# The memory's norm moved behind its matrix product

**Trace summary.** The page is one execution under the profiler, slowest core; times in us unless marked ns, Lnnn a source line. Parts: engine busy times, 40 slices in busy tenths (PEclk is TensorE's granted clock), DMA queues, the critical chain, the costliest instruction groups (busy, mean ns, idle before and its releaser), DMA issues.

```text
span 2382.6 us, 31373 instructions
## 1 busy us (share of the span) xinstructions
PE 2265.2 (95%) x10156; PEld 1826.7 (77%) x10156; DVE 1217.7 (51%) x2102; ACT 844.8 (35%) x1551; POOL 149.6 (6%) x195
## 2 busy tenths in 40 slices
PE   5798779999899899999999999999999999999999
PEld 4686658887678677777777778888888888887887
DVE  6885567544665744444465656633433333334332
ACT  6433244433234333333344444422222222223221
POOL 0000000001122111111111111000000000000000
PEclk9999889999999999999999999999999999999999
DMA  8664412225643422222222222222222222222443
GB/s 327 242 232 159 174 65 98 98 98 201 236 154 108 148 82 79 76 74 79 71 71 69 73 67 88 84 98 97 97 96 97 96 94 95 96 96 87 148 147 110
DMA packets 74730, 280.39 MB, mean 118 GB/s; under 512 B 8596, under 2 KB 11412, under 8 KB 66208
## 3 DMA queue, kind: packets, MB, share of 16 engines
q1 hardware_dynamic: 68880, 263.59, 32.3%
q0 software_dynamic: 3040, 9.46, 1.1%
q10 hardware_dynamic: 2736, 6.42, 0.7%
HBM read 269.98 MB, written 9.46 MB: 117 GB/s over the span
## 4 chain that ended last, share of the span: by engine, by line
PE 81%; issue 7%; DVE 6%; DVEq 2%; ACT 2%; DMA 1%; ACTq 1%; SPq 0%; POOLq 0%; POOL 0%
PE bank L385 25%; PE bank L387 24%; PE bank L386 24%; DVE w_lo L379 3%; PE bank L467 3%; PE bank L497 2%; PE bank L481 1%; DVEq L374 1%; PE bank L505 1%; ACT w_hi L369 1%; DVE x_lo L1690 1%; DMA w_raw<-stream 0%; DVEq L1605 0%; DMA mem_raw<-mem_features 0%; PE bank L470 0%
## 5 line engine op out<-in xcount | busy, mean ns | idle before, releaser
L385 PE MATMUL bank<-x_hi,w_hi 128*128 128x512 f32 x2896 | 1166.8, 403 | 72.5 <-DVE w_lo L379 41.9
L387 PE MATMUL bank<-x_hi,w_lo 128*128 128x512 f32 x2896 | 1140.7, 394 | 0.0
L386 PE MATMUL bank<-x_lo,w_hi 128*128 128x512 f32 x2896 | 1140.6, 394 | 0.0
L379 DVE TENSOR_TENSOR w_lo<-w_raw,w_hi 128x512 fp32r<-128x512 f32 x692 | 490.2, 708 | 943.4 <-ACT w_hi L369 927.0
L369 ACT ACTIVATE w_hi<-w_raw 128x512 fp32r<-128x512 f32 x692 | 437.2, 632 | 1032.2 <-PE bank L387 920.4
L385 PEld LDWEIGHTS bank<-x_hi,w_hi 128*128 128x128 f32 x2896 | 552.0, 191 | 211.2 <-issue 42.8
L386 PEld LDWEIGHTS bank<-x_lo,w_hi 128*128 128x128 f32 x2896 | 552.4, 191 | 117.4 <-issue 6.3
L387 PEld LDWEIGHTS bank<-x_hi,w_lo 128*128 128x128 f32 x2896 | 551.3, 190 | 118.2
L1334 DVE CUSTOM_DVE_ANT_0 wmod<-wmod,c_rows 128x2048 f32<-128x2048 f32 x48 | 109.7, 2287 | 78.2 <-issue 78.2
L767 POOL TENSOR_TENSOR probs<-probs,rden 128x128 f32<-128x128 f32 (+2 forms) x112 | 79.7, 740 | 550.4 <-DVE rden L654 550.4
L565 ACT ACTIVATE probs<-probs,neg_max 128x128 f32<-128x128 f32 (+2 forms) x112 | 57.9, 517 | 95.5 <-DVE neg_max L642 95.2
(11 more groups left out here) (153 smaller groups left out, 1194.0 us busy)
## 6 DMA issues: line engine op xcount, KB each, us to landing
w_raw<-stream SPq DMA_DIRECT2D x346, 512.0 KB, 3.5
wmod<-w_mod_rows SPq DMA_DIRECT2D x48, 1024.0 KB, 6.6
front_raw<-stream SPq DMA_DIRECT2D x16, 1024.0 KB, 7.4
x<-x_features SPq DMA_DIRECT2D x4, 1024.0 KB, 18.4
x_in<-x_features SPq DMA_DIRECT2D x16, 256.0 KB, 4.7
x_store<-tmp POOLq DMA_DIRECT2D x16, 256.0 KB, 3.0
x_back<-x_store SPq DMA_DIRECT2D x16, 256.0 KB, 4.3
result_features<-result ACTq DMA_DIRECT2D x16, 256.0 KB, 4.1
```

The lines of the kernel that those rows point to most:

```text
L379: nc.vector.tensor_tensor(w_lo[:, q, :], raw_quarter(s), w_hi[:, q, :].bitcast(F32), ALU.subtract).then_inc(lo_ready, 1)
L385: nc.tensor.matmul(bank_ap[:, :tokens], hi, x_hi[:, kx, :], start=start, stop=False)
L386: nc.tensor.matmul(bank_ap[:, :tokens], hi, x_lo[:, kx, :], start=False, stop=False)
L387: return nc.tensor.matmul(bank_ap[:, :tokens], lo, x_hi[:, kx, :], start=False, stop=stop)
```

**Starting point.**

| what | value |
|---|---|
| time, median of 3 runs | 2381.94 us (2381.07 to 2383.51) |
| profiled execution: its own time, its span | 2384.18 us, 2382.6 us |
| TensorE busy in the span | 2265.2 us (95%) |
| VectorE, ScalarE busy in the span | 1217.7 us (51%), 844.8 us (35%) |
| one split of a quarter: high on ScalarE, low on VectorE | 632 ns, 708 ns |
| window 30 to 60 us: TensorE, VectorE, ScalarE busy | 27.95, 24.09, 20.46 of 30 us |
| window 0 to 30 us: TensorE busy | 3.26 of 30 us |
| longest wait of TensorE between 36 and 100 us | 7.0 us, for VectorE's `x_lo` of the front stage |
| first matmul of the front stage | 98.25 us |

**Task.**

```python
def rms_norm_2(x, gain):
    y = x32 * lax.rsqrt(jnp.mean(x32 * x32, axis=-1, keepdims=True) + EPS)
    return y * gain

mkv = rms_norm_2(mem, mem_norm_gain) @ w_mem_kv        # 256 x 2048 @ 2048 x 1024
mk, mv = jnp.split(mkv, 2, axis=-1)
mk = rms_norm_2(mk.reshape(b, mlen, C_HEADS, 128), k_gain)   # per head
# then q . mk, softmax, . mv
```

**Change tried.** The memory is split as it arrives, scaled by its gain (one number per feature) but not by its norm (one number per token). The norm `r_mem` is worked out while the first panels run: the squares on ScalarE come behind the splits, their sums on VectorE behind quarters of panel 0, the sum's matmul ahead of panel 1, the guess and the Newton step within panel 1. Keys: the mean square of a head is multiplied by the square of `r_mem`, and the head's own reciprocal root by `r_mem`. Values: the eviction moves from ScalarE to VectorE and multiplies by `r_mem`. The low parts no longer share memory with the raw memory; they take the place of the squares of `x`, which move to where the raw memory lies.

```diff
 # TensorE
-            pe.wait_ge(mem_summed, 1)
-            nc.tensor.matmul(score[0][:, :MEM], ones[:, :], mem_squares[:, 0, :MEM], ...)
+            def mem_sum():
+                pe.wait_ge(mem_summed, 1)
+                nc.tensor.matmul(score[0][:, :MEM], ones[:, :], mem_squares[:, 0, :MEM], ...)
...
+                if n == 1:
+                    between[0] = mem_sum
 # ScalarE
+            act.wait_ge(cols_loaded, 16)
             for p in range(4):
                 act.wait_ge(mem_loaded[p], 16)
+                for k in range(4 * p, 4 * p + 4):
+                    nc.scalar.activation(memn_hi[:, k, :], mem_raw[:, k, :], ACT.Copy, scale=col("mem_g", k)).then_inc(memn_hi_ready, 1)
+                if p < 3:
+                    split_hi(act, At(p - 3))
+            for p in range(4):
                 nc.scalar.activation(mem_squares[:, p, :], mem_raw[...], ACT.Square).then_inc(mem_square_ready, 1)
-            for q in range(3):
-                split_hi(act, At(q - 3))
-            rstd_guess(act, MEM, At(0))
...
             for n in range(2 * HEADS_C):
                 for s in range(4):
-                    if n == 0 and s < 2:
-                        for k in range(8 * s, 8 * s + 8):
-                            memory_hi(k)
                     split_hi(act, At(4 * n + s))
-                    if n > 0 and s == 0:
+                    if mem_kind(n) == "k" and s == 0:
                         mem_source(n)
+                    if n == 1 and s == 1:
+                        rstd_guess(act, MEM, At(0))
...
-            mem_source(2 * HEADS_C)
 # VectorE
+            def memory_low(k):
+                dve.wait_ge(memn_hi_ready, k + 1)
+                nc.vector.scalar_tensor_tensor(memn_lo[:, k, :], mem_raw[:, k, :], col("mem_g", k), memn_hi[:, k, :].bitcast(F32),
+                                               ALU.mult, ALU.subtract).then_inc(memn_ready, 1)
+            for p in range(4):
+                for k in range(4 * p, 4 * p + 4):
+                    memory_low(k)
+                if p < 3:
+                    split_lo(dve, At(p - 3))
...
+            def mem_norm():
+                rstd_newton(dve, r_mem[:, :], MEM, At(0))
+                nc.vector.tensor_tensor(r_mem_sq[:, :], r_mem[:, :], r_mem[:, :], ALU.mult)
+                dve.drain()
+            def mem_variance(n):
+                dve.wait_ge(misc_full, n + ONE)
+                nc.vector.scalar_tensor_tensor(var[:, :MEM], misc[:, :MEM], 1.0 / P, r_mem_sq[:, :], ALU.mult, ALU.mult)
+                dve.drain().then_inc(misc_free, 1)
+                nc.vector.tensor_scalar(var[:, :MEM], var[:, :MEM], EPS, None, ALU.add).then_inc(var_ready, 1)
+            def mem_values_scaled(n):
+                dve.wait_ge(w_used, 4 * n)
+                dve.wait_ge(misc_full, n - 1 + ONE)
+                nc.vector.tensor_tensor(msrc0[:, :], acc[(n - 1) % 2][:, :MEM], r_mem[:, :], ALU.mult).then_inc(msrc_ready, 1)
+                dve.drain().then_inc(acc_free[(n - 1) % 2], 1)
+            def mem_keys(n):
+                rstd_newton(dve, rs[:, :MEM], MEM, At(n))
+                nc.vector.tensor_tensor(rs[:, :MEM], rs[:, :MEM], r_mem[:, :], ALU.mult)
+                dve.drain()
...
-            for k in range(8):
-                memory_scaled(k)          # 16 such passes and the sums before them are gone from here
...
                     split_lo(dve, At(4 * n + s))
+                    if n == 0 and s == 2:
+                        add_mem_squares()          # 3 passes of 1024
+                    if n == 0 and s == 3:
+                        fold_mem_squares()         # passes of 512 and 256, then mem_summed
+                    if n == 1 and s == 0:
+                        dve.wait_ge(mem_sum_full, 1)
+                        variance(score[0][:, :MEM], MEM, D)
+                    if n == 1 and s == 2:
+                        mem_norm()
+                    if mem_kind(n) == "v" and s == 0:
+                        mem_values_scaled(n)
...
+            mem_values_scaled(2 * HEADS_C)
```

More of the change, by code:

```diff
@@ L249, in program @@
         memn_hi = sb("memn_hi", [P, KT, MEM], F32R, at_x1 + 16 * KB)
-        x_squares = sb("x_squares", [P, 4, 2 * T], F32, at_x1 + 32 * KB)
+        memn_lo = sb("memn_lo", [P, KT, MEM], F32R, at_x1 + 32 * KB)
         mem_raw = sb("mem_raw", [P, KT, MEM], F32, at_x1 + 48 * KB)
-        memn_lo = sb("memn_lo", [P, KT, MEM], F32R, at_x1 + 48 * KB)
+        x_squares = sb("x_squares", [P, 4, 2 * T], F32, at_x1 + 48 * KB)
         mem_plain = sb("mem_plain", [P, 2, MEM], F32, at_w)
@@ L256, in program @@
         r_mem = sb("r_mem", [P, MEM], F32, at_scratch + 3 * KB)
+        r_mem_sq = sb("r_mem_sq", [P, MEM], F32, at_w + 5 * KB)
         q_t = sb("q_t", [P, T], F32, at_x2)
@@ L297, in program @@
         mem_square_ready, mem_summed, mem_sum_full = sem("mem_square_ready"), sem("mem_squares_summed"), sem("mem_sum_full")
-        memn_made, memn_hi_ready, memn_ready = sem("memn_made"), sem("memn_high_ready"), sem("memn_ready")
+        memn_hi_ready, memn_ready = sem("memn_high_ready"), sem("memn_ready")
         mem_plain_ready = sem("mem_plain_ready")
@@ L918, in _ @@
             pe.wait_ge(consts_loaded, 16 * 5)
-            pe.wait_ge(mem_summed, 1)
-            nc.tensor.matmul(score[0][:, :MEM], ones[:, :], mem_squares[:, 0, :MEM], start=True, stop=True).then_inc(mem_sum_full, 1)
+            def mem_sum():
+                pe.wait_ge(mem_summed, 1)
+                nc.tensor.matmul(score[0][:, :MEM], ones[:, :], mem_squares[:, 0, :MEM], start=True, stop=True).then_inc(mem_sum_full, 1)
             def mem_later(n):
@@ L1029, in _ @@
             act.preload_act_table_set("natural_log_exp_and_others")
+            act.wait_ge(cols_loaded, 16)
             for p in range(4):
                 act.wait_ge(mem_loaded[p], 16)
+                for k in range(4 * p, 4 * p + 4):
[3 more added lines that the diff above has]
+            for p in range(4):
                 nc.scalar.activation(mem_squares[:, p, :], mem_raw[:, 4 * p:4 * p + 4, :].rearrange("p k t -> p (k t)"),
                                      ACT.Square).then_inc(mem_square_ready, 1)
-            for q in range(3):
-                split_hi(act, At(q - 3))
-            rstd_guess(act, MEM, At(0))
-            def memory_hi(k):
-                act.wait_ge(memn_made, k + 1)
-                nc.scalar.activation(memn_hi[:, k, :], mem_raw[:, k, :], ACT.Copy).then_inc(memn_hi_ready, 1)
             def mem_source(n):
@@ L1045, in mem_source @@
                 act.wait_ge(misc_full, n - 1 + ONE)
[L1046 to L1051, removed]
+                before = acc[(n - 1) % 2][:, :MEM]
+                nc.scalar.activation(msrc0[:, :], before, ACT.Square).then_inc(msrc_ready, 1)
+                if n > 2:
+                    act.wait_ge(mem_k_ready, n - 2)
+                nc.scalar.activation(mem_plain[:, (n - 1) % 2, :], before, ACT.Copy).then_inc(mem_plain_ready, 1)
                 act.drain().then_inc(acc_free[(n - 1) % 2], 1)
@@ L1063, in square_of_x @@
                 act.wait_ge(x_loaded[p // 2], 16)
+                if p == 0:
+                    act.wait_ge(memn_ready, KT)
                 if p >= 4:
@@ L1344, in mod_biases @@
                                                       cols[:, a + at:a + at + count], ALU.add, ALU.add)
[L1347 to L1364, removed]
             def memory_low(k):
@@ L1368, in memory_low @@
                 dve.wait_ge(memn_hi_ready, k + 1)
-                nc.vector.tensor_tensor(memn_lo[:, k, :], mem_raw[:, k, :], memn_hi[:, k, :].bitcast(F32),
-                                        ALU.subtract).then_inc(memn_ready, 1)
-            for k in range(8):
-                memory_scaled(k)
[L1374 to L1388, removed]
+                nc.vector.scalar_tensor_tensor(memn_lo[:, k, :], mem_raw[:, k, :], col("mem_g", k), memn_hi[:, k, :].bitcast(F32),
+                                               ALU.mult, ALU.subtract).then_inc(memn_ready, 1)
@@ new lines, in _, with add_mem_squares @@
+            for p in range(4):
[3 more added lines that the diff above has]
+                    split_lo(dve, At(p - 3))
+            dve.wait_ge(c_ready, 1)
+            def add_mem_squares():
+                for p in range(1, 4):
+                    dve.wait_ge(mem_square_ready, p + 1)
+                    nc.vector.tensor_tensor(mem_squares[:, 0, :], mem_squares[:, 0, :], mem_squares[:, p, :], ALU.add)
+                    dve.drain()
@@ new lines, in fold_mem_squares @@
+            def fold_mem_squares():
+                for width in (2 * MEM, MEM):
+                    nc.vector.tensor_tensor(mem_squares[:, 0, :width], mem_squares[:, 0, :width],
+                                            mem_squares[:, 0, width:2 * width], ALU.add)
+                    dve.drain()
+                dve.drain().then_inc(mem_summed, 1)
+            def mem_norm():
+                rstd_newton(dve, r_mem[:, :], MEM, At(0))
```

(6 more changed lines are left out.)

**Predicted.** The prediction took VectorE, together with the in-order weight splitting, as the bound. It summed -1.8 us for panel 1's start, +6.9 of added passes and -2 of idle time to about +3: 2385.0 us, range 2379.0 to 2390.0.

**After the run.** The edit hardly moved the run time (+0.22%).

| | before | after |
|---|---|---|
| time, median of 19 runs each | 2381.48 us (2379.25 to 2383.58) | 2386.12 us (2384.10 to 2388.90) |
| ratio after / before | | 1.0022, 95% interval 1.0016 to 1.0028 |
| profiled execution: its own time, its span | 2384.18, 2382.6 us | 2386.80, 2385.2 us |

The change makes the kernel slower by 4.6 us. The page of the kernel after shows nothing of it: the sums of the engines are those of before within 2 us (DVE is VectorE, ACT is ScalarE).

The account below looks back on a forecast made before the run.

Parts of the forecast that it names:

- VectorE is the bound, and what it does later is later at the end: End of the memory stage: VectorE busy 14.25 of 15 us, TensorE waits 7.0 us for it, so its delay reaches the end.
- Panel 1 starts near 38.2 us, so some 1.8 us are won: Panel 1, behind the sum's matmul: starts near 38.2 us, after some six idle us, against near 40 before; gain 1.5 to 2.
- +1.4 for the norm: VectorE, key panels: the late norm with its square adds 1.4 us, part of the 6.9 us of added passes.
- VectorE gets 4.0 us of passes in the key panels and 1.5 in the value panels: VectorE: two added passes in each of four key panels (4.0 us), one in three value panels (1.5), about 0.42 us each.
- Between 30 and 60 us VectorE is idle 5.9 us, which should take up some 2 of the passes: VectorE, 30 to 60 us: idle 5.9 of 30 us, absorbing some 2 us of added passes; no room in value panels.
- The sum.: Whole kernel: -1.8 for the early start, +6.9 of added passes, -2 taken up by idle time, about +3 us.
- The way to the other side: the key panels take up all added passes: Key panels: loads and splits running ahead let them absorb all added passes; 3 us less, 2379; chance 0.15 faster by over 0.2%.

**Why the forecast of a small loss held, and which of its terms were off.**

The forecast was 2385.0 us, some 3 more than before: 1.8 us won at panel 1, 6.9 us of added passes, 2 of them taken up by idle time of VectorE. 2386.12 us was measured.

The main cause: the stage that the change touches runs at VectorE's pace, and the change moves the memory's squares, sums and norm from the head of the stage to a place behind the first splits, where VectorE waits 3.70 us for ScalarE's squares, spends 5 us on the sums, waits 2.86 us for TensorE and 2.30 us for ScalarE, and then adds 5.9 us of VectorE passes that nothing takes up. The early start of the first panel, 8.4 us at its eviction, is spent on the first; the passes make most of the loss. By the ratios the changed kernel took 4.0 us less with its added passes left out alone, 4.5 less with the sum's matmul (and the guess behind it) moved into panel 1 alone, and 9.5 less with the squares and first sums put into the wait for the first weights alone; each of these is known to some 2.6 us.

| kernel | first weights split, us | first head's variance, us | from the variance to the front stage | front stage starts | time against before |
|---|---|---|---|---|---|
| before | 16.89 | 45.03 | 53.22 | 98.25 | |
| changed | 17.60 | 46.72 | 58.64 | 105.36 | 1.0022 |
| changed, norm not applied (added passes out) | 17.28 | 46.41 | 52.71 | 99.12 | 1.0005 |
| changed, sum's matmul after two quarters of panel 1 | 16.46 | 41.61 | 58.66 | 100.27 | 1.0003 |
| changed, squares and first sums in the wait for the first weights | 18.08 | 36.51 | 58.65 | 95.16 | 0.9982 |
| the last, and norm not applied | 17.27 | 35.70 | 52.72 | 88.42 | 0.9958 |

The column from the variance to the front stage splits the five kernels with the change into two groups, 58.65 and 52.7 us, and hangs only on whether the passes are there: they cost 5.9 us. (Without them it is 0.5 us shorter than before, because VectorE's wait right behind the first variance is 0.18 us there and was 0.69.) The first head's variance hangs on where the sums and their matmul stand, and on when the first weights could be split, which differed from one profiled execution to the next. Counted from that split the variance comes after 29.1 us in the changed kernel, with the added passes and without, after 25.2 with the sum's matmul moved, and after 18.4 in the two kernels with the sums in the wait. The two costs, that of the place of the sums and that of the passes, add up: counted from the first split the front stage starts 10.7 us earlier with the sums moved, 5.9 with the passes out, and 16.6 with both.

**VectorE is the bound, and what it does later is later at the end.** Right as to the direction, and roughly as to the size: in the five kernels with the change the front stage starts by +7.1, +0.9, +2.0, -3.1 and -9.8 us against before, and the medians move by +4.6, +0.6, +0.1, -4.8 and -10.2. The front stage waits in every one for VectorE's `x_lo`, the low part of its input.

**Panel 1 starts near 38.2 us, so some 1.8 us are won.** This step failed: the start was right, and 1.7 us were lost. Panel 1 started at 37.74 us, behind the sum's matmul at 37.11 and 5.35 us of idle TensorE (forecast: 36.9 us, some six). But the gain did not reach VectorE. In the changed kernel TensorE's granted clock between 34 and 40 us is 0.50, the 1.2 GHz level. TensorE had idled 3.95 us ahead of the last quarter of panel 0 and took it up at 29.81 us with matmuls 0.12 us apart; from 31.1 us they start 0.21 us apart, and still do at 39.6 us, behind the 5.35 us of idle time ahead of the sum. At 41.4 us, after unbroken work since the sum, they are 0.12 us apart, and the clock is back at 2.4 GHz. By the Trainium skill (TensorE: Matmul & The Clock Gate, "Part 1: The HAM clock gate") an idle TensorE falls to 1.2 GHz and goes back to 2.4 GHz under sustained work; the trace agrees as to the two levels and the rise, while the fall showed some 1.2 us after work had begun again at 29.81 us. In the kernel before, panel 1 ran at the full clock (1.00 between 40 and 50 us, matmuls 0.12 us apart). So in the changed kernel the first quarter of panel 1 came free late: ScalarE split its successor at 40.96 us, after 7.93 us of waiting, and VectorE waited 2.86 us. Only behind that split came the norm's guess, and with a square of `x` it kept ScalarE from the next split and VectorE waiting another 2.30 us. With the norm's 1.5 us on top, the first head's variance came 1.7 us later than before, where the forecast's terms (-1.8 for the start and +1.4 for the norm) gave 0.4 us earlier. This term was off by 2.1 us. That the order of these steps was to blame is shown: with the sum's matmul moved behind two quarters of panel 1, the guess and the sum's variance one split later, and VectorE's passes the same, the variance came 4.0 us earlier counted from the first split, and the time was that of the kernel before. How much of it is TensorE's wait and how much the place of the guess is not shown.

**VectorE gets 4.0 us of passes in the key panels and 1.5 in the value panels.** 5.5 us against the 5.9 measured with the passes left out; the fourth value pass, right ahead of the front stage's `x_lo`, was not in the sum. Each of the four key panels' cycles went from 7.36 to 8.27 us (3.6 us in all), and the four value passes take 0.55 to 0.58 us each with the drain. By the Trainium skill (VectorE: DVE Perf Modes, "The TRN2 errata") an fp32 sum of two tensors with N columns takes (N + 151) / 0.96 ns, checked there at 512 and 2048 columns; carried over to a product of 256 columns this makes 424 ns as an estimate, and the trace has 0.43 us, 0.51 us from one start to the next.

**Between 30 and 60 us VectorE is idle 5.9 us, which should take up some 2 of the passes.** This step failed too. The 5.9 us were real but not where the passes went. The kernel before, in the two later thirds of that stretch:

```profile
40.00:50.00 10.00, 10.00 (x83) 9.89 (x82) 5.89 (x10) 8.37 (x16) 0.00 (x0) 1.00 0.89 348
50.00:60.00 10.00, 9.57 (x79) 9.31 (x78) 9.07 (x14) 8.59 (x15) 1.27 (x2) 1.00 0.99 376
```

VectorE (the third pair) is idle 4.1 us up to 50 us, mostly while panel 1 runs, and 0.9 us behind it. In the steady key panels the idle time was 0.40 us of 7.36, and with the passes it is still 0.30. Next to nothing was taken up: the passes cost their 5.9 us in all three kernels that have them. In the changed kernel VectorE is idle 8.2 of the 30 us, more than before, because of its waits for ScalarE and TensorE.

**The sum.** Forecast +3 us at the front stage and at the end; measured +7.1 us there (1.7 up to the first variance, 5.4 behind it) and +4.6 us at the end, inside the range of 2379 to 2390. The two misses, 2.1 and 1.9 us, went the same way, and that the time still came within 1.1 us of the forecast's 2385.0 is luck: the shift does not carry through whole, which no term foresaw. In the two profiled executions it is 6.3 us when the pooling rows are zeroed (191.0 and 197.3 us), and 5.4 at the last window mean (440.7 and 446.1 us). Their spans differ by 2.6 us where the medians differ by 4.6, because the profiled execution of the kernel before was 2.7 us above its median and that of the changed kernel 0.7. No run settles where the rest is given back.

**The way to the other side: the key panels take up all added passes.** They took up 0.1 us of idle time per cycle.

**What to carry to other kernels.**

Before idle time of an engine is set against new work, find the microseconds: an idle share over 30 us says nothing about the 10 us in which the work lands. Work that is taken off the head of a stage must go where its engines already wait for something else: here the same squares and first sums held up nothing in the wait for the first weights, and cost about 9.5 us of the kernel's time behind the first splits. A matmul that must wait stalls everything behind it in TensorE's order, and with buffers that are split a fixed distance ahead it stalls the engines that fill them as well (VectorE 2.86 us here); two quarters later it waited for nobody.

**What the runs showed of the hardware.**

The cost of late operands at TensorE was larger than the wait. In the changed kernel two waits, 3.95 and 5.35 us, left it at the 1.2 GHz level from 31.1 to about 41 us, its matmuls 0.21 us apart; the twelve matmuls of the first quarter of panel 1 took some 1.1 us longer for it, an estimate from the two spacings of 0.21 and 0.12 us. With the sum's matmul moved into panel 1 the first wait stayed (4.3 us, and the matmuls behind it were 0.21 us apart from the first one on), the second was gone, and the spacing was 0.12 us again from 34.8 us on. In the kernel with the squares and first sums in the wait for the first weights the granted clock between 30 and 40 us was 1.00 and TensorE made 66 matmuls there; in the changed kernel it was 0.55, and 23.
